# Moving the sample's top-k search in among the attention heads of a streaming encoder step

## The chip, the cores and the metric

The program runs on all 8 cores of one Trainium2 chip. Each core has a matmul engine (TensorE, PE in the profile; its weight loads are PEld), VectorE (DVE), ScalarE (ACT), GpSimd (POOL) and a queue (SyncE, SP) that issues the DMAs. Every engine works through its own instructions strictly in the order in which the program issues them, and waits where it needs another's result. The metric is the time of the slowest core, in microseconds (us).

## The reference

One layer of a hybrid encoder, for a prompt of 1024 tokens and eight sample requests of 16 tokens, with shared weights: half-step FFN, token mix, half-step FFN, final norm. The token mix is what this case is about. Cut to what matters:

```python
h = rmsnorm(x);  p = h @ w_in            # one projection: aq ak av | iq ik iw | mq mk mv mif mo | gates
# A: indexer scores, top-k, softmax attention over the selected keys (8 query heads, one K/V head)
score = einsum('bqhs,bqh->bqs', relu(q_idx . k_idx), w_idx) * IDX_SCALE     # where chunk-causal, else -inf
_, sel = lax.top_k(score, top_k)                      # 256 of 1024 keys (prompt), 132 of 528 (sample)
attn = softmax(q . k[sel] * DH**-0.5 - alibi * dist) @ v[sel]
# B: mLSTM matrix memory, 4 heads, chunkwise, with multi-head norm and sigmoid output gate
x = x + w_out( sigmoid(g_A) * (attn @ w_bA) + sigmoid(g_B) * (mlstm @ w_bB) )
```

## The kernel before

Each core has 128 prompt rows and one sample request of 16 rows as its own; keys, values and the mLSTM state need all prompt tokens, so those projections are computed for all tokens on every core. The first FFN takes until about 760 us of the span; then comes the token mix, then the second FFN for the own rows.

**Weight pairs and tiles.** The mix streams its weights in pairs of 256 columns, each 1 MB: SP loads it (`raw`), ScalarE makes the high half (`w_hi`, `split_hi`), GpSimd and, in some pairs, VectorE the low half (`w_lo`, `split_lo`), and TensorE multiplies it in two tiles of 128 columns, (p, 0) and (p, 1). Tiles of the own rows go to two PSUM banks in turn; VectorE adds up and evicts each (`own_sum`). The order of the pairs is `weight_pairs()`: index, iq, mk, mv, mv, mq, aq, aq, og, og, eight sig (the gate projections), then the branches at pair 18 and after. Pairs 3 to 13 have their low half from GpSimd alone; from pair 14 on VectorE makes half of it.

**Jobs.** All other work of the mix is cut into jobs that stand behind certain tiles (`misc_jobs()`, `put(pair, tile, ...)`); every engine follows the one list ORDER of tiles and jobs. A job's matmuls write one of three PSUM slots, given out in turn (job number modulo 3), and a slot is free when its last job was read by ScalarE ("A") or VectorE ("V"). Per head i of the attention there are L i (logits on TensorE; VectorE adds distances and mask, L2150; ScalarE's exponential, L1692), T i (transposes, L1487; ScalarE copies them to `PT`, L1699) and O i (values, L1495; VectorE scales, L2155, L2158). L 8, T 8 and O 8 are the sample's, for its eight heads together; `rep` spreads the sample's selection over them. Of the mLSTM, V t and U t update the state with token tile t (t = 8 is the sample's); S, N, I and H make the own rows' output (0) and the sample's (1), with a head norm (`head_norm`) between I and H that goes to ScalarE for a root and back. Q and QS transpose the attention's output for the branches. ScalarE reloads a table when it changes between exponential, sigmoid and root.

**The top-k search** is a bisection over the bits of the score: 31 steps, each of which counts on VectorE how many scores are at least the candidate (L1925, 1024 columns for the prompt, 528 for the sample; the upper 16 bits on bf16 copies `tops_p` and `tops_s`), and then builds the next candidate in three small instructions that wait for one another (L1953, L1957, L1960). `select_step` takes prompt and sample together, count beside count, so that one covers the other's latency. `select_end` settles ties in pieces (an equality, a running sum L1979, two more passes) and turns S into the mask with distances (L1992). `SELECT_AFTER` says after which tile or job how many steps are run; the prompt's S is done just ahead of head 0.

Names that the change touches: `ATTEND` (10: the pair at which head 0 stands), `MORE_RAW` (15: from there on four raw buffers, of which two lie where S was, so that they wait for L 7), `MORE_W` (18: from there on a third buffer for split weights).

Of the kernel before, what the change touches and what calls it, by code (L numbers as in the profile page):

```python
# [35 lines left out]
P = 128  # L36
# [15 lines left out]
HA = 8  # L52
# [722 lines left out]
ATTEND = 10  # L775
# [53 lines left out]
def misc_jobs():  # L829
# [40 lines left out]
def mix(nc, ctx, M, K, io, out, xT, xT_at, early_raw, early_in):  # L870
# [8 lines left out]
    MORE_RAW, MORE_W = ATTEND + 5, ATTEND + 8  # L879
# [5 lines left out]
    DVE_BLOCKS = [4 if p == 2 else 0 if p < ATTEND + 4 else 2 if N_WIN + 2 <= p < N_WIN + N_BR + 2 else 4  # L885
# [19 lines left out]
    for s, g in enumerate(SEGS):  # L905
# [16 lines left out]
    with ExitStack() as mem, M.scope():  # L922
# [51 lines left out]
        tops_p, tops_s = M.at("tops_p", [P, SEQ], M.last, BF16), M.at("tops_s", [DEC_SEQ, LS], M.last + 2 * SEQ, BF16)  # L974
        hits_16 = M.at("hits_16", [P, SEQ + LS], M.last + 2 * (SEQ + LS), BF16)
# [32 lines left out]
        sq_h, done_mark = M.low("sq_h", [P, DV]), M.low("done_mark", [1, 32])  # L1008

# [89 lines left out]
        with nc.Block() as block:  # L1099
# [111 lines left out]
            def _(pe):  # L1211
# [208 lines left out]
                def S_(o, w):  # L1420
                    own_done(pe, 5, 1)
# [110 lines left out]
            def _(act):  # L1532
# [162 lines left out]
                def T_(o, i):  # L1695
# [7 lines left out]
                    if i == 0:  # L1703
                        head_root(0)
# [46 lines left out]
            def _(dve):  # L1751
# [147 lines left out]
                def score(o, g):  # L1899
# [20 lines left out]
                steps = [0]  # L1920

                def counted(j, limit, op=ALU.is_ge, views=VIEWS):
                    n, view, cols = views[j]
                    found = hits if views is VIEWS else hits_16
                    chain(v.tensor_scalar(found[0:n, j * SEQ:j * SEQ + cols], view, limit, None, op, ALU.add,  # L1925
                                          accum_out=cnt[0:n, j:j + 1]))

                def select_begin(js=(0, 1)):

                    dve.wait_ge(adm_ok, 1)  # L1930
                    for j in js:
                        counted(j, 0.0)
                    chain.wait()
                    for j in js:
                        chain(v.tensor_scalar(neg[:, j:j + 1], cnt[:, j:j + 1], float(WANT[j]), -1.0, ALU.is_lt, ALU.mult))
                    chain.wait()
                    for j in js:
                        n, view, cols = VIEWS[j]
                        chain(v.tensor_scalar(cand[:, j:j + 1], neg[:, j:j + 1], -1 << HALF_BITS, 1 << (N_BITS - 1),
                                              ALU.bitwise_and, ALU.bitwise_xor))  # L1940
                        chain(v.tensor_scalar(neg_low[:, j:j + 1], neg[:, j:j + 1], (1 << HALF_BITS) - 1, None, ALU.bitwise_and))
                        chain(v.tensor_copy(TOPS[j][1], view.bitcast(BF16).rearrange("p (n two) -> p n two", two=2)[:, :, 1]))
# [372 lines left out]
```

## Time and profile before

| | us |
|---|---|
| median of 3 runs (lowest to highest) | 1236.09 (1235.56 to 1237.02) |
| the profiled execution | 1236.21 |
| its span, first to last instruction, slowest core (core 6) | 1234.3 |
| spans of the eight cores | 1223.4 to 1234.3 |
| busy: PE, DVE, ACT, POOL | 1145.6, 895.0, 575.5, 843.3 |
| start of tile (8, 0), start of tile (17, 0) in the span | 931.11, 1047.60 |

Times in rows count from the start of the span of core 6. A busy TensorE says little by itself, as its matmuls overlap; the idle stretches ahead of an instruction, with what ended them, and the distances from start to start say more. PEclk is the granted share of TensorE's clock: 1.00 is 2.4 GHz, 0.50 is 1.2 GHz.

### The profile page before, as it was taken

The page shows a single profiled execution, that of the slowest core. Times are in us where ns is not written, and L with a number is a line of the kernel's source. Part 1 is how long each engine was busy: PE and PEld are TensorE (multiplying, and loading weights), DVE is VectorE, ACT ScalarE, POOL GpSimd, SP SyncE. Part 2 cuts the span into 40 slices and gives each one's busy share as a digit, 9 for nine tenths or more (in the row PEclk, how much of TensorE's full clock was granted, in tenths as well). Part 3 has the DMA queues.
Part 4 walks back from the last instruction along what each step waited for, and adds up shares of the span by engine and source line. Part 5 has one row for each costly group of instructions (what it writes and reads, how often), then busy time and mean ns, then how long its engine had stood idle before and what let it go on. Part 6 is the DMA issues. An engine that isn't in the chain of part 4 may idle for free. (4 is left out here: it accounts for less than half of the span.)

```text
span 1234.3 us, 23507 instructions; the slowest of 8 cores (1223.4 to 1234.3 us)
## 1 busy us (share of the span) xinstructions
PE 1145.6 (93%) x8722; PEld 1099.3 (89%) x8722; DVE 895.0 (73%) x1610; ACT 575.5 (47%) x1044; POOL 843.3 (68%) x594
## 2 busy tenths in 40 slices
PE   1989999999999999999999997997888998999997
PEld 1889999999999999999999997877787667989997
DVE  3977787777777967777777767668999644865665
ACT  4544444444444534444444444532145644666662
POOL 0589989999987599999998993521136213758872
PEclk9999999999999999999999998899898888999999
DMA  7222222222223122222222221112024107757782
GB/s 201 110 77 102 97 103 103 89 88 100 104 103 126 46 103 104 103 103 104 103 104 104 104 103 46 59 33 89 25 81 149 43 4 241 252 202 260 267 253 78
DMA packets 22498, 140.92 MB, mean 114 GB/s; under 512 B 3070, under 2 KB 4430, under 8 KB 7282
## 3 DMA queue, kind: packets, MB, share of 16 engines
q1 hardware_dynamic: 22386, 139.43, 32.6%
q8 instruction: 70, 1.15, 0.4%
q14 instruction: 42, 0.34, 0.1%
HBM read 137.55 MB, written 1.65 MB: 113 GB/s over the span
## 5 line engine op out<-in xcount | busy, mean ns | idle before, releaser
L569 POOL TENSOR_TENSOR f1w_lo<-f1raw,f1w_hi 128x512 fp32r<-128x512 f32 x224 | 323.0, 1442 | 66.2 <-ACT f1w_hi L471 49.3
L306 PE MATMUL f1ps<-f1xs_lo,f1w_hi 128*128 128x260 f32 x1248 | 355.4, 285 | 7.6 <-DVE f1xs_lo L301 4.1
L308 PE MATMUL f1ps<-f1xs_hi,f1w_hi 128*128 128x260 f32 x1248 | 354.6, 284 | 0.0
L307 PE MATMUL f1ps<-f1xs_hi,f1w_lo 128*128 128x260 f32 x1248 | 354.0, 284 | 0.0
L1177 POOL TENSOR_TENSOR w_lo<-raw,w_hi 128x1024 fp32r<-128x1024 f32 (+2 forms) x77 | 195.8, 2555 | 209.7 <-ACT w_hi L1541 209.6
L569 POOL TENSOR_TENSOR f1w_lo<-f1ts,f1w_hi 128x512 fp32r<-128x512 f32 x160 | 231.7, 1448 | 47.8 <-ACT f1w_hi L471 37.0
L306 PEld LDWEIGHTS f1ps<-f1xs_lo,f1w_hi 128*128 128x128 f32 x1248 | 236.7, 190 | 10.2 <-issue 3.9
L308 PEld LDWEIGHTS f1ps<-f1xs_hi,f1w_hi 128*128 128x128 f32 x1248 | 237.1, 190 | 0.0
L307 PEld LDWEIGHTS f1ps<-f1xs_hi,f1w_lo 128*128 128x128 f32 x1248 | 236.9, 190 | 0.0
L306 PE MATMUL f1ps<-f1h_lo,f1w_hi 128*128 128x260 f32 x704 | 200.9, 285 | 8.9 <-DVE xT L643 8.9
L307 PE MATMUL f1ps<-f1h_hi,f1w_lo 128*128 128x260 f32 x704 | 199.8, 284 | 0.0
L308 PE MATMUL f1ps<-f1h_hi,f1w_hi 128*128 128x260 f32 x704 | 199.3, 283 | 0.0
L471 ACT ACTIVATE f1w_hi<-f1raw 128x512 fp32r<-128x512 f32 x224 | 139.6, 628 | 115.7 <-PE f1ps L308 112.9
L471 ACT ACTIVATE f1w_hi<-f1ts 128x512 fp32r<-128x512 f32 x160 | 100.7, 630 | 164.7 <-PE f1ps L308 161.8
L619 DVE TENSOR_TENSOR f1ev<-f1ev,f1ps 128x260 f32<-128x260 f32 x280 | 113.8, 418 | 85.0 <-PE f1ps L308 84.5
L643 DVE SCALAR_TENSOR_TENSOR xT<-f1ps,xT 128x520 f32<-128x520 f32 x176 | 121.2, 696 | 66.1 <-PE f1ps L308 62.0
L306 PEld LDWEIGHTS f1ps<-f1h_lo,f1w_hi 128*128 128x128 f32 x704 | 133.2, 189 | 12.2 <-issue 11.7
L1541 ACT ACTIVATE w_hi<-raw 128x1024 fp32r<-128x1024 f32 x120 | 118.3, 1037 | 40.9 <-PE m_ps L1295 34.5
L308 PEld LDWEIGHTS f1ps<-f1h_hi,f1w_hi 128*128 128x128 f32 x704 | 133.4, 189 | 0.0
L307 PEld LDWEIGHTS f1ps<-f1h_hi,f1w_lo 128*128 128x128 f32 x704 | 133.0, 189 | 0.0
L607 DVE TENSOR_TENSOR f1ts<-f1raw 128x512 f32<-128x512 f32 x80 | 106.9, 1336 | 17.5 <-POOL f1w_lo L569 15.3
L1294 PE MATMUL m_ps<-x,w_hi 128*128 128x288 f32 x352 | 89.7, 298 | 3.1 <-DVE x L2189 3.1
(332 smaller groups left out, 2123.9 us busy)
## 6 DMA issues: line engine op xcount, KB each, us to landing
raw<-in_w_stream SPq DMA_DIRECT2D x48, 1024.0 KB, 5.2
f1raw<-in_w_up SPq DMA_DIRECT2D x44, 1024.0 KB, 5.1
f1raw<-in_w_down SPq DMA_DIRECT2D x22, 1024.0 KB, 5.1
raw<-in_w_down SPq DMA_DIRECT2D x8, 896.0 KB, 5.5
xT<-in_x SPq DMA_DIRECT2D x8, 520.0 KB, 10.7
raw<-in_w_down SPq DMA_DIRECT2D x4, 1024.0 KB, 6.5
out_y<-x_own SPq DMA_DIRECT2D x4, 144.0 KB
out_kv<-kvT SPq DMA_DIRECT2D x1, 520.0 KB
```

The source lines that it names most:

```text
L306: nc.tensor.matmul(out, w_hi, x_lo, start=first, stop=False)
L307: nc.tensor.matmul(out, w_lo, x_hi, start=False, stop=False)
L308: return nc.tensor.matmul(out, w_hi, x_hi, start=False, stop=final)
L471: nc.scalar.activation(slot(w_hi, j), source(j), ACT.Copy).then_inc(hi_ok, 1)
L569: nc.gpsimd.tensor_tensor(slot(w_lo, j), source(j), slot(w_hi, j).bitcast(F32), ALU.subtract)\
L607: v.tensor_tensor(ts[:, q % TS], a, b, ALU.subtract).then_inc(t_ok, 1)
L619: v.tensor_tensor(ev[:, b + dst], ev[:, b + src], bank(s), ALU.add).then_inc(ad_ok, 1)
L643: v.scalar_tensor_tensor(x, src, 0.5, x, ALU.mult, ALU.add).then_inc(dn_ev, 1)
L1177: last = g.tensor_tensor(w_lo[WB[q]][:, k], raw[RAW[q]][:, k], w_hi[WB[q]][:, k].bitcast(F32), ALU.subtract)
L1294: t_.matmul(o[:, 0:2 * NO], hi[:, k, cols], moving, start=seg_.start and k == todo[0], stop=False)
L1541: s_.activation(w_hi[WB[q]][:, k], raw[RAW[q]][:, k], ACT.Copy).then_inc(hi_ok, 1)
```

## The change

The search is taken apart. `select(j)` runs one step of the prompt (j = 0) or of the sample (j = 1) alone, with own counters; the prompt's 37 calls stand between "score" and tile (6, 1) (`PROMPT_AFTER`), the sample's 33 stand by threes after the eleven tiles (8, 0) to (13, 0) (`SAMPLE_AFTER`), with flags of their own (`flags_s`). The two pairs of attention queries move ahead of mq. Head 0 moves from pair 10 to pair 8; S, N, I, U 7, H and V 8 move a few heads later, relative to the heads; the first head norm goes from T 0 to T 5. The sample's attention moves to the end: rep at (14, 0), L 8 at (14, 1), T 8 at (15, 1), O 8 at (16, 0), QS at (16, 1). The raw buffers where S was are used from pair 14 on, the third split buffer from pair 19 on.

```diff
-ATTEND = 10
+ATTEND = 8
+SAMPLE_AT = 14
+HEAD_NORM_AT = 5
...
-    pairs = [("index", 0), ("iq", 0), ("mk", 0), ("mv", 0), ("mv", 1), ("mq", 0)]
-    pairs += [(kind, x) for kind, n in (("aq", 2), ("og", 2), ("sig", 8), ("branch", N_BR), ("out", N_OUT), ("up", FT))
+    pairs = [("index", 0), ("iq", 0), ("mk", 0), ("mv", 0), ("mv", 1), ("aq", 0), ("aq", 1), ("mq", 0)]
+    pairs += [(kind, x) for kind, n in (("og", 2), ("sig", 8), ("branch", N_BR), ("out", N_OUT), ("up", FT))
...
+    for i in range(HA + 2):
         n = 2 * ATTEND + i
-        put(n // 2, n % 2, ("L", i, "V"), ("T", i - 1, "A"), ("O", i - 2, "V"))
-        if i == 3:
+        if i < HA:
+            put(n // 2, n % 2, ("L", i, "V"))
+        if 1 <= i <= HA:
+            put(n // 2, n % 2, ("T", i - 1, "A"))
+        if i >= 2:
+            put(n // 2, n % 2, ("O", i - 2, "V"))
+        if i == 4:
+            put(n // 2, n % 2, ("S", 0, "V"), ("N", 0, "A"))
+        if i == 5:
+            put(n // 2, n % 2, ("I", 0, "V"), ("U", 7, "V"))
+        if i == 7:
             put(n // 2, n % 2, ("H", 0, "V"), ("V", 8, "A"))
-        if i == 4:
+        if i == 8:
             put(n // 2, n % 2, ("S", 1, "V"), ("N", 1, "A"))
-        if i == 5:
+        if i == 9:
             put(n // 2, n % 2, ("I", 1, "V"), ("U", 8, "V"))
...
+    put(ATTEND + 5, 0, ("Q", 0, "AV"))
+    put(ATTEND + 5, 1, ("H", 1, "V"))
+    put(SAMPLE_AT, 0, ("rep", 0, "V"))
+    put(SAMPLE_AT, 1, ("L", HA, "V"))
+    put(SAMPLE_AT + 1, 1, ("T", HA, "A"))
+    put(SAMPLE_AT + 2, 0, ("O", HA, "V"))
+    put(SAMPLE_AT + 2, 1, ("QS", 0, "A"))
...
-    MORE_RAW, MORE_W = ATTEND + 5, ATTEND + 8
+    MORE_RAW, MORE_W = SAMPLE_AT, N_WIN + 1
...
-    SELECT_AFTER = {("job", "score", 2 * NI - 1): 3, ("job", "rows", 0): 5, ("job", "ends", 0): 5, ("job", "prev", 0): 5,
-                    ("job", "dec", 0): 3}
-    SELECT_AFTER.update({("tile", (9 + n) // 2, (9 + n) % 2): 1 for n in range(9)})
-    SELECT_AFTER.update({("tile", 9, 0): 3, ("tile", 9, 1): 3, ("tile", 10, 0): 1, ("job", "U", NTP - 1): 1, ("job", "T", 1): 1})
+    PROMPT_AFTER = {("job", "score", 2 * NI - 1): 5, ("job", "rows", 0): 4, ("job", "ends", 0): 6, ("job", "prev", 0): 6,
+                    ("job", "dec", 0): 5, ("tile", 4, 1): 5, ("tile", 5, 0): 2, ("tile", 5, 1): 2, ("tile", 6, 0): 1,
+                    ("tile", 6, 1): 1}
+    SAMPLE_AFTER = {("tile", ATTEND + n // 2, n % 2): 3 for n in range(11)}
...
-                def select_step(bit, js=(0, 1)):
-
-                    views = TOPS if bit >= HALF_BITS else VIEWS
+                def select_step(j, bit):
+
+                    n = VIEWS[j][0]
                     chain.wait()
-                    for j in js:
-                        n = views[j][0]
-                        counted(j, cand[0:n, j:j + 1].bitcast(F32), views=views)
...
+                def select(j):
+
+                    step = steps[j]
+                    steps[j] += 1
+                    if step == 0:
+                        select_begin(j)
+                    if step < N_BITS:
+                        select_step(j, N_BITS - 1 - step)
+                    elif j == 0:
+                        select_end(j, step - N_BITS)
+                    else:
+                        for piece in ((0, 1), (2, 3, 4))[step - N_BITS]:
+                            select_end(j, piece)
...
-                    if i == 0:
+                    if i == HEAD_NORM_AT:
                         head_norm(0)
...
-                    for _ in range(SELECT_AFTER.get(item, 0)):
-                        if steps[0] < N_BITS:
-                            select_step(N_BITS - 1 - steps[0])
-                        else:
-                            select_end(steps[0] - N_BITS)
-                        steps[0] += 1
-                assert steps[0] == N_BITS + 8
+                    for j, after in enumerate((PROMPT_AFTER, SAMPLE_AFTER)):
+                        for _ in range(after.get(item, 0)):
+                            select(j)
+                assert steps == [N_BITS + 6, N_BITS + 2]
```

## Rows read from the trace of the kernel before

**Rows 1.** Busy time by stretch: us, PE, PEld, DVE, ACT, POOL, PEclk, DMA share, GB/s

```profile
831.20:957.10 125.90, 106.18 (x659) 95.29 (x658) 117.15 (x402) 43.44 (x95) 40.45 (x17) 0.92 0.26 92
957.10:1047.60 90.50, 80.68 (x503) 65.18 (x503) 46.20 (x106) 47.56 (x81) 21.03 (x9) 0.89 0.29 94
931.10:1047.60 116.50, 101.87 (x650) 83.65 (x648) 71.61 (x169) 60.97 (x111) 37.52 (x15) 0.88 0.33 110
```

**Rows 2.** Timeline of VectorE, one search step: start, us, line, operation, count

```profile
861.93 1.28 DVE L1925 TENSOR_SCALAR_CACHE_REDUCE hits<-tops_p,sel_cand 128x1024 bf16<-128x1024 bf16 x1
...
863.14 0.75 DVE L1925 TENSOR_SCALAR_CACHE_REDUCE hits<-tops_s,sel_cand 16x528 bf16<-16x528 bf16 x1
...
863.82 0.20 DVE L1953 TENSOR_SCALAR sel_flipped<-sel_cand 128x1 int32<-128x1 int32 x2
...
864.67 1.28 DVE L1925 TENSOR_SCALAR_CACHE_REDUCE hits<-tops_p,sel_cand 128x1024 bf16<-128x1024 bf16 x1
```

**Rows 3.** Timeline of VectorE, the search's end and head 0

```profile
947.05 3.91 DVE L1979 TENSOR_TENSOR_SCAN rel<-rel 128x1024 f32<-128x1024 f32 x1
951.06 3.12 DVE L1982 SCALAR_TENSOR_TENSOR rel<-rel,sel_need 128x1024 f32<-128x1024 f32 x1
...
955.49 0.45 DVE L1800 TENSOR_REDUCE sig<-m_ps 128x144 f32<-128x288 f32 x1
955.86 1.21 DVE L1992 SCALAR_TENSOR_TENSOR S<-S,dist_p_sb 128x1024 f32<-128x1024 f32 x1
...
957.65 1.20 DVE L2150 CUSTOM_DVE_ANT_0 lg<-S,m_ps 128x1024 f32<-128x1024 f32 x1
```

**Rows 4.** Timeline of TensorE, one state update and one head's slot

```profile
914.05 0.66 PE L1416 MATMUL m_ps<-vaug,kw 128*64 128x129 f32 x8
...
974.36 1.98 PE L1473 MATMUL m_ps<-kvT,aqd 64*128 64x512 f32 x4
976.27 1.09 PE L1487 MATMUL m_ps<-ident_sb,lg 128*128 128x128 f32 x8
977.21 2.00 PE L1495 MATMUL m_ps<-kvtok,PT 128*128 128x64 f32 x16
979.05 0.61 PE L1455 MATMUL m_ps<-ident_sb,num 128*128 128x128 f32 x4
```

**Rows 5.** TensorE's waits, 931.1 to 1047.6, first and last of eight: us, times, longest

```profile
PE m_ps L1487 <- ACT lg L1692: 3.6, 1, 3.6
...
PE m_ps L1404 <- DVE done_mark L1759: 0.5, 1, 0.5
```

**Rows 6.** TensorE by stretch: busy, PEclk; slow stretches with their sum, two tiles

```profile
945.30:952.00 6.70, 5.92 (x33) 0.50 0.42 157
...
sum 26.50, PE 25.11; mean PE 6.28
...
1009.66:1013.58 3.92, 3.92 (x18) 0.51 0.00 0
972.19:974.36 2.17, 2.17 (x18) 1.00 0.00 0
```

**Rows 7.** Timeline of ScalarE, one head behind a table load

```profile
971.24 1.28 ACT L1692 ACT_TABLE_LOAD   x1 [0.60 <-DVE att_nm L2150]
972.53 1.15 ACT L1692 ACTIVATE lg<-lg,att_nm 128x1024 f32<-128x1024 f32 x1
...
973.68 1.00 ACT L1699 ACTIVATE PT<-m_ps 128x1024 f32<-128x1024 f32 x1
```

**Rows 8.** Timeline of VectorE: state update, head norm behind ScalarE, weight split

```profile
917.91 0.60 DVE L2068 SCALAR_TENSOR_TENSOR St<-St,dec,m_ps 128x129 f32<-128x129 f32 x2
...
968.77 0.16 DVE L2114 TENSOR_TENSOR ml_sc<-ml_iv,ml_rs 128x4 f32<-128x4 f32 x1 [1.74 <-ACT ml_rs L1682]
...
1026.19 2.56 DVE L1796 TENSOR_TENSOR w_lo<-raw,w_hi 128x1024 fp32r<-128x1024 f32 x1 [4.82 <-ACT w_hi L1541]
```

**Rows 9.** Timeline of GpSimd, the low half of one pair

```profile
918.00 4.73 POOL L1177 TENSOR_TENSOR w_lo<-raw,w_hi 128x1024 fp32r<-128x1024 f32 x2 [2.14 <-ACT w_hi L1541]
```

More of the change, by code:

```diff
@@ L972, in mix @@
         diag = M.at("diag", [P, NT * P], M.last)
[L974 to L975 removed]
+        tops_p, hits_p = M.at("tops_p", [P, SEQ], M.last, BF16), M.at("hits_p", [P, SEQ], M.last + 2 * SEQ, BF16)
         hits = M.low("hits", [P, SEQ + LS], U8)
@@ L1008, in mix @@
         sq_h, done_mark = M.low("sq_h", [P, DV]), M.low("done_mark", [1, 32])
+        flags_s = M.low("flags_s", [DEC_SEQ, 2, LS])
+        tops_s, hits_s = M.at("tops_s", [DEC_SEQ, LS], M.last, BF16), M.at("hits_s", [DEC_SEQ, LS], M.last + 2 * LS, BF16)
         rows_at = xT_at + FT * 2 * NO * 4
@@ L1914, in score @@
                         dve.wait_ge(acc_ok, 2 * NI)
-                        select_begin()
+                        dve.wait_ge(adm_ok, 1)
                 VIEWS = ((P, S[:], SEQ), (DEC_SEQ, Ss[:], LS))
                 TOPS = ((P, tops_p[:], SEQ), (DEC_SEQ, tops_s[:], LS))
+                FOUND = ((hits[:, 0:SEQ], hits[0:DEC_SEQ, SEQ:]), (hits_p[:], hits_s[:]))
                 WANT = (TOPK, TOPK_S)
[L1920 to L1926, printed above, removed]
@@ L1928, in select_begin, with counted @@
-                def select_begin(js=(0, 1)):
-                    dve.wait_ge(adm_ok, 1)
-                    for j in js:
-                        counted(j, 0.0)
+                steps = [0, 0]
+                FLAGS = (rel[:], flags_s[:])
+                def counted(j, limit, op=ALU.is_ge, top=False):
+                    n, view, cols = (TOPS if top else VIEWS)[j]
+                    chain(v.tensor_scalar(FOUND[top][j], view, limit, None, op, ALU.add, accum_out=cnt[0:n, j:j + 1]))
+                def select_begin(j):
+                    n, view, cols = VIEWS[j]
+                    counted(j, 0.0)
@@ L1933, in select_begin @@
                     chain.wait()
-                    for j in js:
-                        chain(v.tensor_scalar(neg[:, j:j + 1], cnt[:, j:j + 1], float(WANT[j]), -1.0, ALU.is_lt, ALU.mult))
+                    chain(v.tensor_scalar(neg[:, j:j + 1], cnt[:, j:j + 1], float(WANT[j]), -1.0, ALU.is_lt, ALU.mult))
                     chain.wait()
[L1937 to L1942, printed above, removed]
@@ new lines, in select_begin @@
+                    chain(v.tensor_scalar(neg_low[:, j:j + 1], neg[:, j:j + 1], (1 << HALF_BITS) - 1, None, ALU.bitwise_and))
+                    chain(v.tensor_copy(TOPS[j][1], view.bitcast(BF16).rearrange("p (n two) -> p n two", two=2)[:, :, 1]))
+                def select_step(j, bit):
+                    n = VIEWS[j][0]
+                    chain.wait()
+                    counted(j, cand[0:n, j:j + 1].bitcast(F32), top=bit >= HALF_BITS)
+                    if bit == HALF_BITS:
+                        chain(v.tensor_scalar(flipped[:, j:j + 1], cand[:, j:j + 1], 1 << bit >> 1, neg_low[:, j:j + 1],
+                                              ALU.bitwise_xor, ALU.bitwise_xor))
+                    else:
+                        chain(v.tensor_scalar(flipped[:, j:j + 1], cand[:, j:j + 1], 1 << bit >> 1, None, ALU.bitwise_xor))
@@ L1971, in select_end @@
                     chain.wait()
-                    if piece in (0, 6):
+                    if piece == 0:
                         counted(j, limit, ALU.is_gt)
-                    if piece in (1, 6):
+                    if piece == 1:
                         chain(v.tensor_scalar(flags, view, limit, None, ALU.is_equal))
-                        chain.wait()
                         chain(v.tensor_scalar(need[0:n, j:j + 1], cnt[0:n, j:j + 1], -1.0, float(WANT[j]), ALU.mult, ALU.add))
-                    if piece in (2, 7):
+                    if piece == 2:
@@ L2119, in T_ @@
                 def T_(o, i):
[L2121 removed]
+                    if i == HEAD_NORM_AT:
                         head_norm(0)
@@ L2245, in shared_inputs @@
                              w_in[:, :, C_AK:C_AK + P]], axis=2)]
-    pairs += [cols(w_in, at) for at in [C_IQ, C_MK, C_MV, C_MV + W, C_MQ, C_AQ, C_AQ + W, C_MO, C_MO + W] +
+    pairs += [cols(w_in, at) for at in [C_IQ, C_MK, C_MV, C_MV + W, C_AQ, C_AQ + W, C_MQ, C_MO, C_MO + W] +
               [C_SG + W * x for x in range(8)]]
```

44 lines of the change are left out of this document (13 added, 31 removed).

## The prediction

> **What bounds the kernel now.** I read the trace by stretches first. From the start of the top-k search to its end VectorE is busy for 117.15 of 125.9 us; in the heads' stretch behind it, up to tile (17, 0), for 46.20 of 90.5 [rows 1]. So the search bounds the first stretch, and VectorE is half idle in the second. The reader is to see there the invitation that this change accepts: move the sample's part of the search into the idle half.
>
> The timeline of VectorE shows what one step costs: the prompt's count starts at 861.93, the sample's at 863.14, the three small pairs run from 863.82, and the next step starts at 864.67, 2.74 us in all [rows 2]. The search ends with the write of S at 957.07, and head 0's mask-and-add starts at 957.65 [rows 3].
>
> The timeline of TensorE shows a head's slot at full clock: tile 2.17 [rows 6], logits 1.91, transposes 0.94, values 1.84 [rows 4], 6.86 us together. The waits show why 116.5 us pass between tiles (8, 0) and (17, 0): eight waits that add up to 14.5 [rows 5]. The clock rows show the rest: four stretches at half clock (granted 0.50), 26.5 us with TensorE busy for 25.1 [rows 6]; half of that, 12.6 us, is what they cost. What is left, 116.5 - 14.5 - 12.6 = 89.4 us, is TensorE's own work there.
>
> **The change, up to tile (8, 0).** The prompt's step alone isn't in the trace. It must cost its count (1.21 to the next start) and at least half of the 0.85 that three pairs take, so 1.64; at most 2.74, if nothing is saved. I take 1.81: count 1.21, and 0.60 for three small instructions whose latency no second problem covers any more. The sample's step alone: 0.68 + 0.62 = 1.30, between 1.1 and 1.53. Both together are 3.11 where 2.74 were: the change buys no VectorE time, it adds 31 x 0.37 = 11 us and shifts 40.
>
> VectorE is the bound from 831.22 on, so its own account gives the time: opening count, sign and top halves 2.3 (3.4 before), 31 steps 56.1, and between them the work that was there already (evictions of pairs 2 to 4, gate rows, ends, prev, columns), 17.6 as in the trace, waits for ScalarE included. All 31 bits are fixed at 907.2. Then the four query evictions at 0.76 (an eviction, 0.37 to the next start [rows 3], and a scaling taken as equal), three state updates at 0.6 [rows 8] and the closing pieces. In the trace the scan takes 3.91 and its successor 3.12 [rows 3], both while GpSimd splits weights; I expect GpSimd idle at that place (its split of pair 7 is over), so 2.2 and 1.3, and keep the 3.5 us for the range. With 2.3 us of waiting for tile (6, 1), S is ready at 922, 35 us earlier than 957.07.
>
> That gain is not TensorE's. It waits in this stretch too: for the eviction of (5, 0), behind five steps, 5.4 us, and for U 0's slot, behind the scan, 4.5 us. Tile (6, 1) ends at 920; two tiles and six small jobs (0.6 each, [rows 4]) lead to 927.8, and pair 8's low half (4.7 on GpSimd [rows 9], begun a microsecond behind ScalarE's) to 928.5. Before, tile (8, 0) starts at 931.1. **Gain: 2.6 us.** Moving aq ahead of mq costs nothing here: three pairs in another order, the same number of loads. The copy of aq for odd heads leaves SP at 921 instead of 931, and load 10 behind it too; both arrive before they are wanted.
>
> **From tile (8, 0) to (17, 0).** The jobs between these two tiles are the same in both orders (U and V 5 to 8, all heads, S, N, I, H, rep, Q, QS), laid out differently. So the 89.4 us of TensorE stay, and the question is what waits and clock cost. VectorE now runs, in its order, eviction 0.37, three sample steps 3.9, head 1.21, output 0.4: 5.9 us in a slot of 6.86. In a plain slot this hides. Elsewhere three PSUM slots, handed round in order, make TensorE wait for the head's read: it ends 5.5 us after the tile's end (0.37 + 3.9 + 1.21), where TensorE is ready for the next job after 4.7 (1.91 + 0.94 + 1.84). Going through the jobs:
> (8, 1): U 6 needs U 5's slot, behind the opening and three steps: 1.1; T 0 needs U 6's slot, behind three more: 3.0.
> (10, 0): S 0 needs L 4's slot: 0.8; N 0 needs T 3's copy, which ScalarE makes after L 4's exponential (1.15 and 0.9 to 1.0, [rows 7]): 1.35.
> (10, 1): I 0 behind L 5: 0.8; U 7 behind T 4's copy, after a table load (1.28) and L 5's exponential: 2.7.
> (11, 1): the head norm at T 5 sends VectorE through ScalarE and back (it waited 1.74 in the trace, [rows 8]; here 2.2, behind an exponential and a copy). O 5: 0.6; H 0 needs L 7's slot: 3.7; V 8 needs T 6's copy, table load again: 2.8.
> (13, 1) to (16, 0): H 1 behind the second head norm 1.4; tile (14, 0) behind VectorE's half of its weights (2.56 under GpSimd, [rows 8]) 3.5; rep behind the last three sample steps, which run only then, 3.1; tiles (15, 0) and (16, 0) behind their weights, whose split stands on ScalarE and VectorE behind H 1 and L 8, 2.1 and 3.3.
> Sum: 30.3 us of waits, against 14.5. **Loss: 15.8 us.**
>
> **The clock.** Before, each of the four slow stretches followed a wait of 1.7 to 3.6 us, and a tile took 3.92 instead of 2.17 [rows 5, 6]. The waits above stand in five clusters of 4 us or more. Five stretches as dear as those before (3.15 each) would cost 15.8. But where VectorE sets the end, slow matmuls only fill a wait that is counted already. Behind T 0 and behind U 7 the next tile is on the path, about 2 us each (1.75 for the tile and a little of the head); behind V 8 a tile and the next jobs, 3; behind rep 1; at tile (16, 0) none. That makes 8 us, half. Bounds: 0 and 15.8. Against the 12.6 that go: **a gain of 4.6**, between -3.2 and 12.6.
>
> **Sum.** The profiled execution took 1236.2 us, its span 1234.3, 1.9 around it; the median of the runs shown is 1236.1, so both serve. 1236.2 - 2.6 + 15.8 - 4.6 = 1244.8; I say 1244. From tile (17, 0) on, order and durations are unchanged.
>
> **ScalarE's tables.** The heads now enclose the sigmoid of og, so the exponential's table is loaded once more (for L 0, L 5, L 7, L 8). A load takes 1.28 us and the exponential starts 0.01 behind it [rows 7]. The Trainium skill, ScalarE: Activation LUTs, section What ACT_TABLE_LOAD costs, counts a drain of about 1.38 us to each switch, 2.66 in all. By it U 7 and V 8 would each wait 1.4 us longer and the sum would be near 1248; the row has no such gap ahead of the exponential, so the row is taken, and 0.05 of forecast C's chance, inside its range, is left to the longer switch.
>
> **Rivals.** (A) The heads do run faster. VectorE's idle half takes the sample steps, the heads start with S ready, and at the tail ScalarE and VectorE come in time for the weights. Then the waits are those of (8, 1), 4.1, H 1, 1.4, and half of the 12.75 in the heads, together 12, with two slow stretches (6.3): 89.4 + 12 + 6.3 = 107.7 instead of 116.5, and 1236.2 - 2.6 - 8.8 = 1225. For it: 46.20 of 90.5 us. Against it: VectorE's time is free in the wrong places, while TensorE computes what VectorE needs next. It decides as soon as the waits and the clock's cost in the stretch stay below 27 us (14.5 + 12.6 before, 2.6 gained ahead of it, 2.5 to be seen). Chance 0.22 (1225 to 1233).
> (B) The two cancel: of the 13.4 us of waits from H 1 to (16, 0) only 2 come true, as weights and rep are ready in time, and the clock is as dear as before: 18.9 + 12.6 = 31.5 against 27.1, 1236.2 - 2.6 + 4.4 = 1238. Chance 0.15 (1234 to 1238.5).
> (C) My forecast, 0.63: likeliest 1244, own range 1239 to 1256; its upper end has the clock at 15.8 (1252) and the scan under GpSimd (3.5).
> That the search isn't shorter at all (2.74 a step even alone) would be 29 us more on VectorE and end above 1256; the small instructions' 0.85 for three pairs speak against it, and I give it no chance of its own.
>
> **Range and chances.** 1228 to 1256 leaves out the better half of A and the far end of C. About 0.2% (2.5 us) is what a measurement of this kernel can tell from no change. Faster 0.22, same 0.15, slower 0.63.
>
> **What would show it.** Right: a prompt step of 1.81 and a sample step of 1.30; S written near 922; tile (8, 0) near 928; waits of TensorE between (8, 0) and (17, 0) near 30 us, the largest for H 0, V 8, rep and the tiles (14, 0) and (16, 0); tile (17, 0) later than 1047.6. Wrong: that tile before 1045, slots of 7 us all through the heads, or no wait for weights at the tail. The forecast fails first if the tail's order on ScalarE and VectorE is kinder than I read it, and then if the clock stays up through waits of 3 us.

## The result, and the profile after

The changed kernel is slower. Its profiled execution took 1252.32 us, another one 1252.29; the kernel before took 1236.55 us (median of 4 runs, 1235.56 to 1237.37) beside it. The ratio is **1.0119, with a 95% interval of 1.0082 to 1.0157**. The slowest core is core 0 now, with a span of 1250.4 us, and the other seven take 1242.8 to 1248.1.

One thing is needed to read the numbers below: in the executions behind the experiments some cores, of the kernel before too, lose some 13 us in the first FFN stretch (tile (8, 0) then starts near 938 instead of 926) or some 15 us in the second, so a kernel's time is read from its ratio, and a stretch between two tiles of one core, with the range over the eight cores.

The same stretches as in [rows 1], cut at tile (8, 0) and tile (17, 0), on core 0 of the changed kernel (columns as there):

```profile
831.20:928.30 97.10, 84.00 (x518) 76.88 (x516) 82.44 (x230) 30.48 (x66) 23.93 (x11) 0.95 0.22 77
928.30:1058.90 130.60, 106.63 (x647) 87.69 (x647) 83.51 (x276) 56.56 (x105) 33.85 (x14) 0.83 0.28 97
1058.90:1250.40 191.50, 176.84 (x1378) 175.26 (x1376) 124.95 (x220) 110.71 (x172) 129.14 (x68) 0.97 0.63 213
```

Tile (8, 0) comes at 928.28 instead of 931.11, 2.8 us sooner. From there to tile (17, 0) it takes 130.6 us instead of 116.5; over the eight cores 126.5 to 130.7 instead of 107.9 to 116.9. From tile (17, 0) to the end it takes 191.5 us instead of 186.7. Together: -2.8 + 14.1 + 4.8 = 16.1 us, the difference of the two spans.

The search did what was hoped of it. VectorE's timeline has two prompt steps, the tie's running sum with its successor, and the write of S:

```profile
903.82 1.28 DVE L1936 TENSOR_SCALAR_CACHE_REDUCE hits<-S,sel_cand 128x1024 uint8<-128x1024 f32 x1
...
905.64 1.28 DVE L1936 TENSOR_SCALAR_CACHE_REDUCE hits<-S,sel_cand 128x1024 uint8<-128x1024 f32 x1
...
910.95 2.28 DVE L1978 TENSOR_TENSOR_SCAN rel<-rel 128x1024 f32<-128x1024 f32 x1
913.27 1.28 DVE L1980 SCALAR_TENSOR_TENSOR rel<-rel,sel_need 128x1024 f32<-128x1024 f32 x1
...
920.45 1.22 DVE L1989 SCALAR_TENSOR_TENSOR S<-S,dist_p_sb 128x1024 f32<-128x1024 f32 x1
```

A prompt step alone takes 1.82 us (2.74 for both in [rows 2]), the running sum 2.28 (3.91 in [rows 3]), and S is ready at 921.7 instead of 957.07. What became of those 35 us is to be seen between the reads of heads 0 and 1 (L2161), further down the same timeline:

```profile
937.33 1.20 DVE L2161 CUSTOM_DVE_ANT_0 lg<-S,m_ps 128x1024 f32<-128x1024 f32 x1
...
938.84 0.74 DVE L1936 TENSOR_SCALAR_CACHE_REDUCE hits_s<-tops_s,sel_cand 16x528 bf16<-16x528 bf16 x1
...
940.12 0.75 DVE L1936 TENSOR_SCALAR_CACHE_REDUCE hits_s<-tops_s,sel_cand 16x528 bf16<-16x528 bf16 x1
...
941.42 0.75 DVE L1936 TENSOR_SCALAR_CACHE_REDUCE hits_s<-tops_s,sel_cand 16x528 bf16<-16x528 bf16 x1
...
942.60 0.60 DVE L2079 SCALAR_TENSOR_TENSOR St<-St,dec,m_ps 128x129 f32<-128x129 f32 x2
...
943.18 1.20 DVE L2161 CUSTOM_DVE_ANT_0 lg<-S,m_ps 128x1024 f32<-128x1024 f32 x1
```

Three sample steps, 1.30 us apart, run ahead of U 6 and of head 1's read. U 6's slot is the one that T 0 wants. TensorE's waits from tile (8, 0) to (17, 0), which answer to [rows 5] (us, times, longest; eight of fourteen):

```profile
PE m_ps L1465 <- DVE att_nm L2161: 3.3, 1, 3.3
PE m_ps L1304 <- DVE w_lo L1806: 3.1, 1, 3.1
PE m_ps L1304 <- issue: 2.8, 1, 2.8
PE m_ps L1497 <- DVE done_mark L1769: 2.5, 1, 2.5
PE m_ps L1414 <- ACT PT L1709: 2.4, 1, 2.4
PE m_ps L1426 <- ACT PT L1709: 2.4, 1, 2.4
...
PE m_ps L1447 <- ACT PT L1709: 1.5, 1, 1.5
...
PE m_ps L1426 <- DVE done_mark L1769: 1.4, 1, 1.4
```

The first is H 0, then tile (14, 0), tile (16, 0), T 0, V 8 and U 7; the last two are N 0 and U 6. All fourteen make 24.4 us, where eight made 14.5. The clock followed them. Five stretches at half clock, cut to a tenth of a us (columns as in [rows 1]; answers to [rows 6]):

```profile
943.00:949.80 6.80, 6.50 (x26) 5.96 (x27) 2.17 (x6) 4.04 (x5) 2.15 (x1) 0.53 0.00 0
969.90:976.70 6.80, 6.36 (x26) 5.36 (x27) 1.16 (x4) 3.39 (x7) 0.00 (x0) 0.50 0.46 154
983.50:990.40 6.90, 5.93 (x26) 4.91 (x27) 1.50 (x5) 4.31 (x12) 3.36 (x2) 0.51 0.01 2
1003.90:1014.10 10.20, 6.38 (x28) 5.60 (x29) 3.72 (x12) 7.21 (x12) 1.38 (x1) 0.50 0.58 186
1031.20:1044.90 13.70, 10.79 (x37) 9.01 (x38) 11.80 (x25) 2.15 (x3) 2.65 (x2) 0.50 0.24 78
sum 44.40, PE 35.95 PEld 30.84 DVE 20.35 ACT 21.11 POOL 9.55; mean PE 7.19 PEld 6.17 DVE 4.07 ACT 4.22 POOL 1.91
```

44.4 us of the stretch run at 1.2 GHz, where it was 26.5. TensorE is busy for 36.0 of them, and half of that is 18 us. By the other account, 130.6 less 24.4 of waits less the 89.4 of work leaves 16.8, and the two agree to 1.2 us.

So the sum of the forecast, term by term, in us:

| term | forecast | measured |
|---|---|---|
| tile (8, 0) sooner | -2.6 | -2.8 |
| waits, (8, 0) to (17, 0): 14.5 before | 30.3, +15.8 | 24.4, +9.9 |
| clock, same stretch: 12.6 before | 8.0, -4.6 | 16.8, +4.2 |
| from tile (17, 0) on | 0 | +4.8 |
| sum | 1244.8 | 1252.3 |

### The profile page after: what moved, and what is told of

The parts are those of the page before. It is cut to its first block and busy times, and to the rows that moved or that the text cites. A ratio compares the mean times of both kernels' runs of the same rounds, so it can differ in the third digit from the quotient of the medians.

```text
span 1250.4 us, 23504 instructions; the slowest of 8 cores (1242.8 to 1250.4 us)
## 1 busy us (share of the span) xinstructions
PE 1149.0 (92%) x8722; PEld 1102.2 (88%) x8722; DVE 900.0 (72%) x1610; ACT 575.4 (46%) x1044; POOL 839.7 (67%) x594
## 5 line engine op out<-in xcount | busy, mean ns | idle before, releaser
L1187 POOL TENSOR_TENSOR w_lo<-raw,w_hi 128x1024 fp32r<-128x1024 f32 (+2 forms) x77 | 192.4, 2509 | 233.4 <-ACT w_hi L1551 233.4
L1551 ACT ACTIVATE w_hi<-raw 128x1024 fp32r<-128x1024 f32 x120 | 118.4, 1036 | 38.1 <-PE m_ps L1305 37.1
L1304 PE MATMUL m_ps<-xo,w_hi 128*128 128x288 f32 x272 | 83.6, 338 | 13.3 <-DVE aq L1845 6.0
```

The lines of the kernel that those rows point to most:

```text
L1187: last = g.tensor_tensor(w_lo[WB[q]][:, k], raw[RAW[q]][:, k], w_hi[WB[q]][:, k].bitcast(F32), ALU.subtract)
L1304: t_.matmul(o[:, 0:2 * NO], hi[:, k, cols], moving, start=seg_.start and k == todo[0], stop=False)
L1551: s_.activation(w_hi[WB[q]][:, k], raw[RAW[q]][:, k], ACT.Copy).then_inc(hi_ok, 1)
```

## The experiments

Two theories of the loss stood against each other. **Order on VectorE:** the sample's steps stand in VectorE's queue ahead of what TensorE waits for, and TensorE's clock falls in those waits. **The layout:** the waits come from the new places of S, N, I, H, U 7, V 8 and the head norms between the heads, and the steps hide. "Spread" kernels below keep all of the change but the places of the sample's steps and the third split buffer, which they use from pair 18 on, as before the change.

### Without the sample's bits

```diff
                     steps[j] += 1
+                    if j and 0 < step < N_BITS:
+                        return
```

> The changed kernel without 30 of the 31 bits of the sample's search (its first step, its closing pieces and everything else stay; the sample's selection is not made). Theory (order on VectorE): three sample steps, 3.9 us, in front of each head's read are what delays PSUM slots and copies in (8, 1) to (12, 1), where TensorE waits 15.4 us in all. Without them at most 5 us stay (behind a table load at U 7 and V 8, and H 0), half the slow-clock stretches of the heads go too, and tile (8, 0) to (17, 0) takes 108 to 115 us instead of 130.6; the kernel 1228 to 1236, about the time before. Rival (the layout): the waits come from where S, N, I, H, U 7 and V 8 now stand between heads and from the first head norm at T 5; then more than 10 us of the 15.4 stay and the kernel takes over 1244.

Ratio 0.9937 (0.9889 to 0.9984). The stretch takes 103.1 to 106.3 us, and 10.7 us of waits are left in it. On core 4:

```profile
924.80:996.90 72.10, 69.16 (x487) 55.11 (x487) 29.62 (x83) 42.58 (x80) 23.64 (x10) 0.98 0.36 126
996.90:1031.00 34.10, 26.78 (x163) 24.48 (x161) 21.43 (x44) 14.15 (x25) 10.24 (x4) 0.85 0.34 111
```

VectorE loses 32 us of work in the stretch and TensorE gains 24. The layout by itself is faster than the kernel before (107.9 to 116.9). So the steps make the loss, and VectorE's idle half did not hide them.

### The steps behind the reads

```diff
-    SAMPLE_AFTER = {("tile", ATTEND + n // 2, n % 2): 3 for n in range(11)}
+    SAMPLE_AFTER = {("job",) + AT[ATTEND + n // 2, n % 2][-1][:2]: 3 for n in range(11)}
```

> The same work as the changed kernel, but the three sample steps of each slot stand behind the slot's last job on VectorE instead of behind its tile. Theory (order on VectorE): it is the place and not the amount; the steps then run while TensorE computes the next tile and its logits. The waits for U 6, T 0, S 0, N 0 and U 7 shrink to 4 us together from 8.6, the whole stretch from tile (8, 0) to (17, 0) to 115 to 120 us, the kernel to 1237 to 1242. Second theory (the amount): VectorE's 3.9 us in a slot of 6.9 are too much wherever they stand, as tile evictions and outputs then come late; under 4 us gained, 1248 or more. Rival (the layout): no gain at all, 1252.

Ratio 1.0057 (1.0005 to 1.0108), about 1243 us; the stretch takes 116.7 to 120.4, as the first theory had it, the time comes out just above its 1242. U 6 and S 0 no longer wait, T 0 waits 2.0, N 0 0.8, U 7 1.1: 3.9 us where 4 were expected. So about half of the 24 us that the steps cost was the place of the same 33 calls. What stayed is H 0 (2.8) and V 8 (2.9), behind a slot in which the head norm and three steps meet, and the tail: tile (14, 0) 3.7 and rep 2.9.

### The second head norm later

```diff
-            put(n // 2, n % 2, ("I", 1, "V"), ("U", 8, "V"))
-    put(ATTEND + 5, 0, ("Q", 0, "AV"))
-    put(ATTEND + 5, 1, ("H", 1, "V"))
-    put(SAMPLE_AT, 0, ("rep", 0, "V"))
+    put(ATTEND + 5, 0, ("Q", 0, "AV"), ("I", 1, "V"), ("U", 8, "V"))
+    put(SAMPLE_AT, 0, ("H", 1, "V"), ("rep", 0, "V"))
```

> Only the tail is touched: I 1 and U 8 go from (12, 1) to (13, 0) behind Q, H 1 to (14, 0) ahead of rep. Theory: tile (14, 0) waits 3.1 us since ScalarE makes its weights' high half only after the squares, table load and root of the second head norm; with the norm behind the split, the waits for H 1 (1.6) and tile (14, 0) (3.1) and the slow tile after it (1.75) go: 5 to 7 us, the kernel at 1245 to 1248. Rival: VectorE's chain of the norm, rep and the last sample steps only shift, and the waits come back at H 1, rep and tile (15, 0): within 2 us of 1252.

The rival was right. Ratio 1.0111 (1.0024 to 1.0197), and (13, 0) to (17, 0) takes 36.8 to 37.8 us instead of 36.0 to 37.2, now with the 1.6 us of work of I 1 and U 8; the whole stretch from (8, 0) takes 124.4 to 130.7 us, where it was 126.5 to 130.7. Tile (14, 0) doesn't wait any more, but H 1 does, for the norm, which now stands behind the last steps on VectorE:

```profile
PE m_ps L1462 <- DVE num L2124: 6.1, 1, 6.1
```

### The waits filled

```diff
+                def fill(n, p, i):
...
+                    for _ in range(n):
+                        t_.matmul(ps[:, bank, 0:80], ident[:], ident[:, 0:80], start=True, stop=True)
...
+                    if (name, x) in FILL:
+                        fill(FILL[name, x], *next(z[1:] for z in ORDER[ORDER.index(("job", name, x)):] if z[0] == "tile"))
```

> The changed kernel with idle TensorE time filled: ahead of eleven of its waits (U 6, T 0, S 0, N 0, U 7, H 0, V 8, H 1, tile (14, 0), rep, tile (16, 0)) 6 to 26 matmuls of 128x80 on the identity into the free bank of the next tile, 179 in all; nothing reads them. It measures the clock's price by itself. If the matmuls hold the clock up and the slow stretches between (8, 0) and (17, 0) are on the path (130.6 - 89.4 of work - 24.0 of waits = 17 us), 9 to 15 us come back: 1237 to 1243. If slow matmuls only fill waits that are there anyway, as the forecast had it for half of them, 4 to 8 us: 1244 to 1248. If the clock falls all the same, the matmuls cost a little: 1252 to 1256.

Ratio 1.0194 (1.0068 to 1.0320), outside all three: the fills were too long. Two lines of core 0's TensorE show it, the fill ahead of T 0 and T 0 itself:

```profile
938.40 4.69 PE L1330 MATMUL m_ps<-ident_sb 128*128 128x80 f32 x40
942.93 1.04 PE L1512 MATMUL m_ps<-ident_sb,lg 128*128 128x128 f32 x8
```

Each matmul of the twenty takes two passes, 0.23 us, and fills a wait of 2.5 with 4.5. All of the loss against the changed kernel lies behind (13, 0), 47.6 us instead of 36.1. But the heads had a second message. From (8, 0) to (13, 0) the fills take 25.2 us in place of 15.0 of waits, and the stretch is as long as without them, 94.3; T 0, at full clock, takes 1.04 instead of 1.97. Ten us came back from the clock and went into the overlong fills. The next run separates the two.

> As the run with filled waits, but with half the matmuls: there each one took 0.23 us at full clock, so that the fills (25 us up to tile (13, 0)) were longer than the waits (15 us) and took their place on the path. Now each fill is as long as the wait that it stands in. If the clock's price is real and the matmuls keep the clock up as they did there, the heads, (8, 0) to (13, 0), go from 94.4 to 83 to 87 us and the stretch to (17, 0) to 116 to 121, the kernel to 1237 to 1242. If slow matmuls only filled waits (the forecast's half), (8, 0) to (13, 0) stays above 90 and the kernel above 1246.

The edit halves the counts (6, 10, 3, 6, 10, 14, 10, 6, 5; 12 and 11 ahead of the two tiles). On core 2:

```profile
925.70:1010.60 84.90, 81.88 (x604) 67.41 (x604) 59.07 (x221) 42.38 (x80) 23.65 (x10) 1.00 0.29 99
1010.60:1048.00 37.40, 34.49 (x230) 32.55 (x229) 24.58 (x56) 14.16 (x25) 10.23 (x4) 0.86 0.34 117
```

(8, 0) to (13, 0) takes 84.9 to 85.0 us on all cores, where the changed kernel takes 89.3 to 94.6 (94.5 on core 0), at a granted clock of 1.00 instead of 0.84. VectorE's work is the same, 59.1 us. The four slow stretches of the heads cost core 0 half of 25.2 busy us, 12.6; 9.6 of them lay on top of the waits, and 3.0 filled one. In the tail the clock still fell (0.86) and nothing was gained, as the fill ahead of H 1 has to wait itself until VectorE has read the bank that it writes: 2.5 us on seven cores (on core 5 it waits 0.9, and the fill ahead of rep 2.4). The stretch to (17, 0) takes 122.3 to 123.4, just over what was expected; the cores without an FFN loss have spans of 1237.6 to 1241.6, and the ratio, 1.0108 (1.0032 to 1.0185), is too wide to show a gain.

### The third buffer

```diff
-    MORE_RAW, MORE_W = SAMPLE_AT, N_WIN + 1
+    MORE_RAW, MORE_W = SAMPLE_AT, N_WIN
...
+                    if q == MORE_W:
+                        act.wait_ge(job_ok, JOB["O", HA] + 1)
```

> The changed kernel with the third split buffer used from pair 18 on, as before the change, instead of from pair 19; ScalarE waits for O 8, which reads the buffer's place last. It tests what made the stretch from tile (17, 0) to the end 191.5 us instead of 186.7. Theory: pair 18 now has to wait for the buffer of pair 16 and for QS on ScalarE, so that the first branch tile waits 1.7 us and the splits of pairs 18 to 20 are behind from there on; with the buffer back, the stretch takes 187 to 189 us and the kernel gains 2.5 to 4.5 us: 1248 to 1250. Rival: it is the late end of the sample's attention (O 8 and QS at pair 16) and the loads, not the buffer: under 1 us.

On core 2, the stretch behind tile (17, 0) and its wait for VectorE that is new:

```profile
1054.80:1243.70 188.90, 175.90 (x1379) 174.02 (x1376) 124.40 (x220) 108.76 (x171) 127.71 (x68) 0.99 0.62 215
```

```profile
PE m_ps L1304 <- DVE sig L1812: 1.4, 1, 1.4
```

All cores take 188.9 to 189.0 instead of 190.5 to 191.8: 2.5 us of the 4.8 are the buffer's, at the lower end of what was expected (the ratio, 1.0103 with 1.0062 to 1.0143, can't show as little). The wait for VectorE is new. Gone are two of the changed kernel, which stand ahead of the first branch tile and some 10 us behind it:

```profile
PE m_ps L1304 <- issue: 1.7, 1, 1.7
...
PE m_ps L1304 <- POOL w_lo L1187: 1.4, 1, 1.4
```

Of the 2.2 us that remain against 186.7, that wait for a tile's sum, which stands on VectorE behind a split and QS (2.40 us there, see the last section), makes 1.4; the rest stays open.

### The steps where VectorE idles

```diff
...
-    SAMPLE_AFTER = {("tile", ATTEND + n // 2, n % 2): 3 for n in range(11)}
+    SAMPLE_AFTER = {("job", "V", 4): 2, ("job", "V", 5): 2, ("job", "L", 0): 2, ("job", "T", 0): 3, ("job", "O", 0): 3,
+                    ("job", "O", 1): 4, ("job", "N", 0): 3, ("job", "U", 7): 4, ("job", "O", 5): 2, ("job", "N", 1): 4,
+                    ("job", "Q", 0): 4}
```

> All of the sample's search, placed where VectorE idles: two steps each behind V 4 and V 5 (before tile (8, 0)), two behind L 0, three or four behind the last job of the slots (8, 1) to (10, 1), none behind (11, 0) with its head norm, two between O 5 and H 0, four behind N 1, none in (12, 1), the last four behind Q; with the third buffer from pair 18 on. Theory (order on VectorE): waits between (8, 0) and (17, 0) of 12 us instead of 24, this stretch at 107 to 113 us, the rest 187 to 189: 1228 to 1235, under the time before. Second theory (the amount): VectorE has no more than three steps to spare in a slot; the stretch stays over 115, the kernel over 1238.

Ratio 0.9977 (0.9933 to 1.0021); the stretch 116.3 to 117.3 us, the second theory's number. But its heads, (8, 0) to (13, 0), take 77.4 to 78.6, 16 less than in the changed kernel; what keeps it up is the tail with 38 to 40. VectorE's timeline on core 4 shows why:

```profile
1011.85 0.68 DVE L2178 TENSOR_TENSOR o_hl<-m_ps,o_hl 128x512 fp32r<-128x512 f32 x1
...
1012.63 0.74 DVE L1941 TENSOR_SCALAR_CACHE_REDUCE hits<-Ss,sel_cand 16x528 uint8<-16x528 f32 x1
...
1018.66 0.76 DVE L1987 SCALAR_TENSOR_TENSOR Ss<-Ss,sel_cand,flags_s 16x528 f32<-16x528 f32 x1
1019.34 0.44 DVE L1815 TENSOR_REDUCE sig<-m_ps 128x144 f32<-128x288 f32 x1
```

From 1012.6 to 1019.4 the last four calls run ahead of tile (13, 1)'s sum and of H 1. Rep, which needs the mask, waits 5.2 us, and ScalarE, which splits pair 15 behind H 1, is late too. The next kernel takes these four out of the tail:

```diff
-                    ("job", "O", 1): 4, ("job", "N", 0): 3, ("job", "U", 7): 4, ("job", "O", 5): 2, ("job", "N", 1): 4,
-                    ("job", "Q", 0): 4}
+                    ("job", "O", 1): 3, ("job", "N", 0): 4, ("job", "U", 7): 4, ("job", "O", 5): 2, ("job", "H", 0): 2,
+                    ("tile", 12, 0): 2, ("job", "N", 1): 4}
```

> As the run with the steps spread behind the reads, but the last four no longer stand behind Q: three steps instead of four in (9, 1), four instead of three behind N 0, two behind H 0, two behind tile (12, 0), four behind N 1, none after. There VectorE ran the last steps until 1019 while tile (14, 0), rep and ScalarE's split of pair 15 stood behind them, and tile (13, 0) to (17, 0) took 38 us. Theory (order on VectorE, at the tail too): rep's 5.2 us and the slow tile behind it go, (13, 0) to (17, 0) takes 31 to 34 us, the whole stretch from (8, 0) 108 to 112; the cores at 1222 to 1227 where no FFN stretch is disturbed, ratio to the kernel before 0.990 to 0.995. Rival: the four steps cost as much in (11, 1) and (12, 0) as they did behind Q; stretch 115 to 117, ratio 0.997.

Ratio **0.9938 (0.9926 to 0.9951)**: faster than both kernels. The stretch takes 108.9 to 112.0 us, the tail 34.0 to 37.1. On core 1:

```profile
926.70:1001.70 75.00, 69.42 (x486) 55.16 (x486) 59.66 (x224) 42.44 (x80) 23.44 (x10) 0.98 0.36 119
1001.70:1035.70 34.00, 26.65 (x161) 24.64 (x160) 20.64 (x43) 16.07 (x27) 11.00 (x5) 0.85 0.35 111
```

VectorE is busy for 59.7 us in the first part, as in the changed kernel (59.1), which took 94.5 us for it. So it was not the amount.

### On top of it: fills, the norm, the sample's logits

> The same with 21 matmuls on the identity in the waits ahead of N 0, U 7 and V 8 (6, 5 and 10; 1.4, 1.2 and 2.3 us at full clock). If the clock falls only through these waits, tiles (10, 1) and (12, 0) run at full clock and another 3 to 5 us come off the heads: ratio 0.986 to 0.992. Rival: what a faster TensorE gains there is lost in a longer wait for VectorE or ScalarE: within 1.5 us of the kernel without fills.

Ratio 0.9901 (0.9866 to 0.9937), whose interval meets that of the kernel without fills. The clock stays at 1.00 up to tile (13, 0), yet the heads take 74.0 us instead of 74.9. There was little to regain: without the fills the tiles behind N 0 and U 7 ran at full clock already, and only V 8 and tile (12, 0) behind it were slow (3.0 us for the tile instead of 2.1). And the 0.9 us are lost again behind (13, 0), where Q waits 1.8 us for the last head's output that it did not wait for before. The whole stretch is as long as without fills: the rival was right.

> The kernel with spread steps and fills, and with I 1 and U 8 moved to (13, 0) behind Q and H 1 to (14, 0), as in the earlier run that moved the second norm. There it gained nothing, as the last sample steps filled VectorE. Theory: with VectorE free the move now does what it was meant to: ScalarE splits pair 14 ahead of the norm, the 3.1 us ahead of tile (14, 0) and the slow tile behind it go, while the norm's round trip of some 5 us hides behind two tiles (4.3 us): (13, 0) to (17, 0) shrinks from 35 to 38 to 32 to 34 us, 2 to 4 us of the kernel. Rival: H 1 waits for the norm instead, in (14, 0), as long as tile (14, 0) did: within 1 us.

The edit is that of the earlier run. (13, 0) to (17, 0) takes 33.5 to 34.8 us on six cores and 37.8 on two, instead of 35.1 to 38.1, although the 1.6 us of work of I 1 and U 8 now count there, and the whole stretch 105.9 to 110.2 instead of 109.1 to 112.1. H 1 and tile (14, 0) no longer wait. Q waits 4.0 for the last head's output, which stands on VectorE behind the four calls after N 1. The same move gained nothing behind the changed kernel's last three calls; without them it gains 2 to 4 us of the stretch. (The two kernels differ elsewhere too.) The ratio, 0.9941 (0.9906 to 0.9976), is not told apart from the last two.

> The kernel with spread steps and fills, and L 8 one tile later, behind (15, 0) instead of (14, 1). Tile (16, 0) waits 2.8 us there; by the timelines because ScalarE's table load and exponential of L 8 stand ahead of its split of pair 16. Theory: with L 8 behind it the split starts as soon as tile (14, 1) frees the buffer, the wait goes, T 8 waits up to 1 us for its exponential: 1.5 to 2.5 us off (13, 0) to (17, 0). Rival: the buffer, free only when tile (14, 1) ends, sets the time, not ScalarE's order; tile (16, 0) still waits over 2 us and nothing is gained.

```diff
-    put(SAMPLE_AT, 1, ("L", HA, "V"))
+    put(SAMPLE_AT + 1, 0, ("L", HA, "V"))
```

Tile (16, 0) doesn't wait any more, so ScalarE's order was its cause, but T 8 waits 2.3 us for its exponential instead of up to 1; the tail takes 33.6 to 36.7, 1.4 us less. Ratio 0.9956 (0.9901 to 1.0011).

### The order of the pairs alone

```diff
-    pairs = [("index", 0), ("iq", 0), ("mk", 0), ("mv", 0), ("mv", 1), ("mq", 0)]
+    pairs = [("index", 0), ("iq", 0), ("mk", 0), ("mv", 0), ("mv", 1), ("aq", 0), ("aq", 1), ("mq", 0)]
...
```

> The kernel before with one part of the change alone: the two pairs of attention queries ahead of the mLSTM query's. The forecast put its cost at nothing: the same work and loads, everything that reads aq or mq comes much later. Theory: within 2 us of the kernel before. Rival: the query evictions, two instructions each on a busy VectorE, come a pair earlier in the search and tile evictions are late by them: 2 to 4 us slower.

Ratio 0.9990 (0.9965 to 1.0015): within 2 us of the kernel before, as the theory had it.

## Why the forecast was right in direction, and where its sizes were off

**The search** went as forecast: a prompt step of 1.82 us (forecast 1.81), a sample step of 1.30 (1.30), the bits fixed at 907.4 (907.2), the running sum and its successor 2.28 and 1.28 (2.2 and 1.3, for which the forecast named no row), S at 921.7 (922). TensorE waited 6.0 us for the eviction of (5, 0) (5.4), but only 2.4 for the slot of U 0 (4.5), as the running sum stood less in its way, and the two tiles behind these waits ran wholly or partly at half clock; that the start of tile (8, 0) came out all the same (928.3, forecast 928.5) is luck, as these errors cancel.

**The waits.** They came where the list had them, as TensorE's timeline gives them (forecast in brackets): U 6 1.40 (1.1), T 0 2.47 (3.0), S 0 0.85 (0.8), N 0 1.53 (1.35), I 0 0.20 (0.8), U 7 2.36 (2.7), O 5 0.47 (0.6), H 0 3.27 (3.7), V 8 2.40 (2.8); H 1 1.63 (1.4), tile (14, 0) 3.12 (3.5), rep 1.45 (3.1), tile (15, 0) 0 (2.1), tile (16, 0) 2.83 (3.3). Up to (13, 0) that is 15.0 against 16.9. In the tail it is 9.0 against 13.4: rep started late anyway behind a slow tile, and tile (15, 0) had its weights, because ScalarE and VectorE split pair 15 while the slow tile (14, 1) and L 8 run. The run without the bits shows that the cause was the one given, and the spread runs that it was the place on the in-order engine.

**The clock: the step that failed.** The forecast put it at 8 us: 7 behind T 0, U 7 and V 8, and 1 in the tail, since "where VectorE sets the end, slow matmuls only fill a wait that is counted already". By the table it is 16.8, past the upper bound of 15.8. Heads and tail have to be taken apart here.

In the heads four stretches ran at half clock where the forecast had three: N 0's wait too is followed by one, with tile (10, 1) in it. Behind T 0's wait the timeline shows how they cost: T 0 itself, tile (9, 0) and the logits of head 2 run slowly one after the other, from 943.3 to 950, with nothing to wait for. TensorE is busy for 25.2 us in the four; half of that, 12.6, is their price, 3.15 each, as forecast [rows 6]. With the waits filled to their length and VectorE's work unchanged, (8, 0) to (13, 0) went from 94.5 to 84.9 us, so 9.6 of the 12.6 were on the path. Most of the other 3.0 filled waits: at full clock the nine waits of the heads, with the fills in them, are 17.4 us long instead of 15.0. The share on the path, three quarters, is what the forecast took for its three stretches (7 of 9.45). The fourth is what it missed: 9.6 instead of 7.

In the tail the sentence held. Tile (14, 0), rep, tile (14, 1) and L 8 take 11.6 us there, 4.8 more than the same four at full clock (2.2, 1.2, 2.2 and 1.2). But VectorE sets the end:

```profile
1037.22 0.76 DVE L1982 SCALAR_TENSOR_TENSOR Ss<-Ss,sel_cand,flags_s 16x528 f32<-16x528 f32 x1
...
1041.96 2.56 DVE L1806 TENSOR_TENSOR w_lo<-raw,w_hi 128x1024 fp32r<-128x1024 f32 x1 [1.30 <-ACT w_hi L1551]
```

Rep needs the first and started at 1038.08; tile (15, 0) needs the second, which ends at 1044.52, and started at 1045.72. An estimate from the durations at full clock: rep would have waited 3.2 us instead of 1.45 (forecast 3.1), and tile (15, 0) 1.9 instead of 0 (forecast 2.1). So 3.7 of the 4.8 us filled waits that the forecast had counted, and 1.1 came on top, where it had 1.

**"From tile (17, 0) on, order and durations are unchanged."** This missed 4.8 us. The forecast has no term for the line of the diff that sets `MORE_W`. With the third buffer at pair 19, pair 18 must wait for pair 16's place, free at the end of tile (16, 1), and ScalarE makes its high half only behind QS's copies:

```profile
1059.98 0.26 ACT L1725 ACTIVATE o_hl<-o_s 128x64 fp32r<-128x64 f32 x1 [0.37 <-ACT o_s L1722]
1060.15 3.89 ACT L1551 ACTIVATE w_hi<-raw 128x1024 fp32r<-128x1024 f32 x4
```

There tile (17, 0) has been running since 1058.9, and the weights of pair 18 are whole at 1064.7. With the buffer back, 2.5 us return.

**The tables.** The exponential of L 8 starts 0.01 us behind its table load:

```profile
1046.68 1.28 ACT L1702 ACT_TABLE_LOAD   x1 [4.75 <-DVE att_nm L2161]
1047.97 0.74 ACT L1702 ACTIVATE lg<-lg,att_nm 128x528 f32<-128x528 f32 x1
```

U 7 and V 8, behind such loads, waited 2.4 us each, less than the 2.7 and 2.8 of the forecast. The Trainium skill, ScalarE: Activation LUTs, section What ACT_TABLE_LOAD costs, adds a drain of about 1.38 us to a switch; the trace has no room for it on either side (the sigmoid's load, 1064.05, starts 0.01 us behind the split of 1060.15), and what the forecast kept for it was not needed.

**Why the sum came close.** In the table the waits are 5.9 too high and the clock 8.8 too low. That these nearly cancel is for the most part no luck: slow matmuls ran where the forecast had a wait, and the table books that time as clock. Booked as the forecast does, the waits are 17.4 and 12.7 us (16.9 and 13.4) and the clock is 10.7 (8). What is left is 2.7 us of the clock, nearly all for the fourth slow stretch, and 4.8 behind tile (17, 0); by these the time came out above the sum of 1244.8, by 7.5 us and inside the range.

**Rival A**, the heads run faster, named the right resource: VectorE's free half does hold 29 of the 33 calls (the other four run ahead of tile (8, 0)), as three of the five spread kernels show at 0.990 to 0.994; the intervals of the other two include 1, and some 2.5 us of the gain are the third buffer's. It lost because of where the change puts them. **Rival B** had the tail's waits at 2 instead of 9, and fell with them.

## What to carry to other kernels

An engine that is idle half of the time has room only where nobody waits for what stands behind the new work in its queue: put such work behind the last read of a slot, not ahead of the first, and look for the idle times one by one in its timeline. Count a wait of TensorE with what the clock adds behind it; here 9.6 us on 15 us of waits in the heads. And when a buffer is moved in the list of pairs, follow its next owner through every engine that fills it.

## What the runs showed of the hardware

The clock can be kept up by matmuls that nobody reads: with fills of 0.9 to 3.3 us in seven waits of the heads the granted clock was 1.00 from (8, 0) to (13, 0), without them 0.84. The length of a wait alone does not tell whether it falls. Ahead of tile (16, 0) TensorE waits 2.8 us, in the changed kernel and on all cores of the spread kernel without the four calls in the tail, and of the same with fills. In the changed kernel the tile then takes 2.1 us on seven cores, at full clock; in the other two 2.6 to 3.1 on every core. Core 0 of the changed kernel, and of the one with fills (columns as in [rows 6]):

```profile
1053.37:1055.40 2.03, 2.03 (x16) 1.00 0.41 65
```

```profile
1028.58:1031.65 3.07, 3.07 (x16) 0.63 0.27 32
```

VectorE's subtraction of two SBUF operands for QS took 0.22 us in the changed kernel, with GpSimd idle, and 2.40 in the kernel with the third buffer moved, where it ended with GpSimd's split of 2.78 us that had begun 0.46 us ahead of it:

```profile
1057.37 2.40 DVE L2182 TENSOR_TENSOR o_hl<-o_s,o_hl 128x64 fp32r<-128x64 f32 x1
```

```profile
1056.91 2.78 POOL L1187 TENSOR_TENSOR w_lo<-raw,w_hi 128x1024 fp32r<-128x1024 f32 x1 [0.55 <-ACT w_hi L1553]
```

The Trainium skill, SBUF — State Buffer, section SBUF: two separate sides, says that the two engines share a pair of ports as a lock for a whole instruction, which a VectorE instruction with two SBUF inputs needs too, and that the loser is blocked; the trace agrees, 0.22 against 2.40. The running sum of the search bears out the same: 2.28 us with GpSimd idle, 3.91 in the kernel before, from 947.05 to 950.96, between two splits on GpSimd:

```profile
945.97 2.83 POOL L1177 TENSOR_TENSOR w_lo<-raw,w_hi 128x1024 fp32r<-128x1024 f32 x1
...
948.77 4.33 POOL L1177 TENSOR_TENSOR w_lo<-raw,w_hi 128x1024 fp32r<-128x1024 f32 x1
```

It ends 2.16 us after the first of them, and the second ends 2.14 us after it.
